# Three-pass products of the mixers: passes as the outer loop, PSUM banks as the inner one

**Trace summary.** How to read it: one execution, slowest core, us unless ns; L and a number is a source line. 1 busy time by engine, 2 the same in 40 slices (tenths; PEclk the granted TensorE clock), 3 DMA queues, 4 the chain that set the end, 5 groups by cost and what they waited for, 6 DMA issues and landing times.

```text
span 1786.0 us, 25430 instructions
## 1 busy us (share of the span) xinstructions
PE 1569.6 (88%) x9805; PEld 1067.7 (60%) x9805; DVE 731.3 (41%) x1143; ACT 423.4 (24%) x571; POOL 57.5 (3%) x82
## 2 busy tenths in 40 slices
PE   7999999998987788788799999999988887888775
PEld 7999999886433233333287988988854342344322
DVE  4544444444322223222264756657443322222223
ACT  5344343433000000000154334334320000000002
POOL 4010000100000000000011000000000000000000
PEclk9999999998998899889899999999989988988896
DMA  8545454458999999999944465465689999999996
GB/s 270 189 148 182 147 181 165 143 211 313 393 423 425 427 425 425 425 427 425 410 168 141 144 210 167 162 198 175 230 334 426 424 425 425 427 425 424 425 427 267
DMA packets 149418, 543.77 MB, mean 304 GB/s; under 512 B 8736, under 2 KB 25456, under 8 KB 116208
## 3 DMA queue, kind: packets, MB, share of 16 engines
q1 hardware_dynamic: 148448, 541.14, 78.0%
q0 software_dynamic: 912, 1.82, 0.4%
HBM read 540.83 MB, written 2.10 MB: 304 GB/s over the span
## 4 chain that ended last, share of the span: by engine, by line
PE 59%; DMA 29%; SPq 6%; DVE 3%; issue 1%; ACT 1%; DVEq 0%; ACTq 0%
PE psum_G L663 33%; DMA ring<-in_moe_w 29%; PE psum_S L663 16%; SPq L508 6%; PE psum_A L663 6%; PE psum_T L663 3%; DVE w_lo L407 1%; ACT w_hi L403 1%; DMA x<-in_x 0%; PE psum_A L670 0%; ACT squares L1141 0%; DVE x L1652 0%; DVE h L1898 0%; PE psum_T L899 0%; PE psum_T L670 0%
## 5 line engine op out<-in xcount | busy, mean ns | idle before, releaser
L663 PE MATMUL psum_A<-ring,arena 128*32 128x512 f32 x1984 | 301.1, 737 | 152.6 <-DMA ring<-in_moe_w 151.0
L407 DVE TENSOR_TENSOR w_lo<-ring,w_hi 128x2048 fp32r<-128x2048 f32 x126 | 289.1, 2298 | 289.4 <-ACT w_hi L403 285.2
L403 ACT CAST w_hi<-ring 128x2048 fp32r<-128x2048 f32 x128 | 244.1, 1908 | 244.7 <-PE psum_G L663 155.6
L663 PEld LDWEIGHTS psum_A<-ring,arena 128*32 128x32 f32 x1984 | 68.1, 122 | 330.5 <-issue 330.2
L1781 DVE COPY arena_two<-psum_A 128x512 f32<-128x512 f32 x64 | 44.2, 691 | 365.4 <-PE psum_A L663 365.0
L1811 DVE TENSOR_TENSOR x<-x,psum_S 128x512 f32<-128x512 f32 x128 | 88.0, 687 | 170.0 <-PE psum_S L663 170.0
L663 PE MATMUL psum_G<-xT_hi,w_hi 128*128 128x256 f32 x512 | 148.8, 291 | 0.9 <-DVE w_lo L407 0.9
L663 PE MATMUL psum_G<-xT_hi,w_lo 128*128 128x256 f32 x512 | 144.8, 283 | 0.0
L663 PE MATMUL psum_G<-xT_lo,w_hi 128*128 128x256 f32 x512 | 144.7, 283 | 0.0
L663 PE MATMUL psum_G<-ring,arena_two 128*32 128x512 f32 x1024 | 120.6, 613 | 18.9 <-DMA ring<-in_moe_w 18.9
L1323 ACT ACTIVATE arena<-psum_T 128x64 f32<-128x64 f32 x64 | 14.3, 223 | 505.0 <-PE psum_T L663 505.0
(11 more groups left out here) (241 smaller groups left out, 2099.9 us busy)
## 6 DMA issues: line engine op xcount, KB each, us to landing
ring<-in_moe_w SPq DMA_DIRECT2D x376, 1024.0 KB, 19.3
ring<-in_sb_w_in SPq DMA_DIRECT2D x48, 1024.0 KB, 5.0
ring<-in_ml_w_in SPq DMA_DIRECT2D x48, 1024.0 KB, 5.1
ring<-in_sb_w_out SPq DMA_DIRECT2D x16, 1024.0 KB, 4.9
ring<-in_ml_w_out SPq DMA_DIRECT2D x16, 1024.0 KB, 5.0
extra_one<-in_moe_w SPq DMA_DIRECT2D x4, 1024.0 KB, 8.0
extra_two<-in_moe_w SPq DMA_DIRECT2D x4, 1024.0 KB, 17.9
x<-in_x SPq DMA_DIRECT2D x2, 1024.0 KB, 5.9
```

Source lines behind the costliest of these rows:

```text
L403: act.copy(w_hi[:, slot_place(j), :], ring[:, slot_place(j), :]).then_inc(hi_made, 1)
L407: dve.tensor_tensor(w_lo[:, slot_place(j), :], ring[:, slot_place(j), :], w_hi[:, slot_place(j), :].bitcast(F32), ALU.subtract).then_inc(l ...
L663: return pe.matmul(dst, lhsT, rhs, start=start, stop=stop, skip_group_check=True)
```

**Starting point.**

| | us |
|---|---|
| runs, median of 3 | 1789.07 |
| the profiled execution's span, first to last instruction | 1786.0 |
| TensorE matmuls, busy | 1569.6 |
| TensorE weight loads, busy | 1067.7 |
| VectorE, busy | 731.3 |
| ScalarE, busy | 423.4 |
| products of layer 0's mixer | about 17 to 420 |
| products of layer 1's mixer | about 903 to 1300 |

**Task.**

```python
qkv = h @ w_in;  q, k, v = split(qkv, 3)             # layer 0, w_in 2048 x 6144
...
out = o @ w_out                                      # w_out 2048 x 2048
proj = h @ w_in;  q, k, v, o, i_raw, f_raw = split   # layer 1, w_in 2048 x 6160
...
out = (sigmoid(o) * hs) @ w_out
```

**Modification.** In `project` and `project_out` each product's three passes are taken apart. `product` and `product_turned` issue one pass n of a product; the loops go over the terms kk, then the passes n, then the banks (and, in layer 0's q and k, the halves of each bank, in the order G0 first half, G1 first half, G0 second half, G1 second half). So two neighbouring matmuls go to different banks. To allow this, both banks are begun ahead of a slot's first matmul, and both get their last matmul at the end of a chunk's last slot. The output's last slot keeps its order. The steps between are issued after pass 1 of a term where they were issued after half of its products.

```diff
-            def three(dst, rows, b, k, w, first, last_one):
...
-                mm(dst, hi[:, k, t], w_hi[:, w[0], w[1]], first, False)
-                mm(dst, hi[:, k, t], w_lo[:, w[0], w[1]], False, False)
-                return mm(dst, lo[:, k, t], w_hi[:, w[0], w[1]], False, last_one)
+            def product(n, dst, rows, b, k, w, first, last_one):
+                rows = rows[1 if n == 2 else 0][:, k, b * P:(b + 1) * P]
+                cols = (w_lo if n == 1 else w_hi)[:, w[0], w[1]]
+                return mm(dst, rows, cols, first and n == 0, last_one and n == 2)
+            def product_turned(n, dst, k, w, first, last_one):
+                cols = (w_lo if n == 2 else w_hi)[:, w[0], w[1]]
+                return mm(dst, cols, (xT_lo if n == 1 else xT_hi)[:, k, :], first and n == 0, last_one and n == 2)
...
                         for hd in range(MLG):
                             begin(hd)
-                            for kk in range(8):
+                        for kk in range(8):
...
+                            event(8 * j + kk)
+                            for n in range(HILO):
+                                for hd in range(MLG):
+                                    last = product_turned(n, psum[f"G{hd}"][:, (j // 2) * T:(j // 2 + 1) * T], k,
...
-                        for hd, kk in ((2 * n + m, kk) for n in range(2) for kk in range(4) for m in range(2)):
+                        for n in range(2):
+                            begin(n)
+                        for kk in range(4):
...
+                            event(8 * j + 2 * kk)
+                            for n in range(HILO):
+                                for hd in (0, 2, 1, 3):
...
+                                if n == 1:
+                                    event(8 * j + 2 * kk + 1)
...
                         for b in range(TB):
                             begin(b)
-                            for kk in range(4):
-                                k = (j % 4) * 4 + kk
-                                event(8 * j + 4 * b + kk)
-                                last = three(psum[group_bank(c, b)][:, :], (xT_hi, xT_lo), b, k,
+                        for kk in range(4):
+                            k = (j % 4) * 4 + kk
+                            event(8 * j + 2 * kk)
+                            for n in range(HILO):
+                                for b in range(TB):
+                                    last = product(n, psum[group_bank(c, b)][:, :], (xT_hi, xT_lo), b, k,
...
+                                if n == 1:
+                                    event(8 * j + 2 * kk + 1)
...
-                    for m, (kk, b) in enumerate(order):
+                    if j == len(OUT_ORDER) - 1:
+                        steps = [(kk, b, p) for kk, b in order for p in range(HILO)]
+                    else:
+                        steps = [(kk, b, p) for kk in range(4) for p in range(HILO) for b in range(TB)]
+                    for m, (kk, b, p) in enumerate(steps):
                         k = 4 * n + kk
-                        event(8 * j + m)
+                        if m % HILO == 0:
+                            event(8 * j + m // HILO)
```

More of the change, by code:

```diff
@@ L768, in gates_spread @@
                 mm(psum[bank][:, 0:T], selector[:, hd, :], g_m, True, True).then_inc(filled[bank], 1)
-            def three(dst, rows, b, k, w, first, last_one):
-                hi, lo = rows
-                t = slice(b * P, (b + 1) * P)
-                mm(dst, hi[:, k, t], w_hi[:, w[0], w[1]], first, False)
-                mm(dst, hi[:, k, t], w_lo[:, w[0], w[1]], False, False)
-                return mm(dst, lo[:, k, t], w_hi[:, w[0], w[1]], False, last_one)
[L778 to L782, removed]
+            def product(n, dst, rows, b, k, w, first, last_one):
[5 more added lines that the diff above has]
+                return mm(dst, cols, (xT_lo if n == 1 else xT_hi)[:, k, :], first and n == 0, last_one and n == 2)
             def project(layer, i, event):
@@ L801, in project @@
                             begin(hd)
-                            for kk in range(8):
[L803 to L812, removed]
+                        for kk in range(8):
+                            k = (j % 2) * 8 + kk
+                            if isinstance(i, int) and i == 0 and j < 2 and kk % 2 == 0:
+                                wait_turned(layer, (k // 2,))
+                            event(8 * j + kk)
+                            for n in range(HILO):
+                                for hd in range(MLG):
+                                    last = product_turned(n, psum[f"G{hd}"][:, (j // 2) * T:(j // 2 + 1) * T], k,
+                                                          (slot_place(j), slice(kk * FF + hd * P, kk * FF + (hd + 1) * P)),
+                                                          k == 0, k == KT - 1)
+                                    if k == KT - 1 and j == 3 and n == HILO - 1:
+                                        last.then_inc(filled[f"G{hd}"], 1)
@@ new lines, in project @@
+                            if isinstance(i, int) and i == 0 and c == 0 and kk % 2 == 0:
+                                wait_turned(layer, (k // 2,))
+                            event(8 * j + 2 * kk)
+                            for n in range(HILO):
+                                for hd in (0, 2, 1, 3):
+                                    bank = group_bank(c, hd // 2)
+                                    last = product_turned(n, psum[bank][:, (hd % 2) * T:(hd % 2 + 1) * T], k,
+                                                          (slot_place(j), slice(kk * COLS + hd * P, kk * COLS + (hd + 1) * P)),
+                                                          k == 0 and hd % 2 == 0, k == KT - 1)
+                                    if k == KT - 1 and hd % 2 == 1 and n == HILO - 1:
+                                        last.then_inc(filled[bank], 1)
+                                if n == 1:
+                                    event(8 * j + 2 * kk + 1)
@@ L831, in project @@
                             begin(b)
-                            for kk in range(4):
-                                k = (j % 4) * 4 + kk
-                                event(8 * j + 4 * b + kk)
-                                last = three(psum[group_bank(c, b)][:, :], (xT_hi, xT_lo), b, k,
-                                             (slot_place(j), slice(kk * COLS, (kk + 1) * COLS)), k == 0, k == KT - 1)
-                                if k == KT - 1:
-                                    last.then_inc(filled[group_bank(c, b)], 1)
+                        for kk in range(4):
[4 more added lines that the diff above has]
+                                    last = product(n, psum[group_bank(c, b)][:, :], (xT_hi, xT_lo), b, k,
+                                                   (slot_place(j), slice(kk * COLS, (kk + 1) * COLS)), k == 0, k == KT - 1)
+                                    if k == KT - 1 and n == HILO - 1:
+                                        last.then_inc(filled[group_bank(c, b)], 1)
+                                if n == 1:
+                                    event(8 * j + 2 * kk + 1)
                     if j % CSLOT != 3:
@@ L947, in project_out @@
                         order = [(kk, b) for b in range(TB) for kk in range(4)]
-                    for m, (kk, b) in enumerate(order):
-                        k = 4 * n + kk
-                        event(8 * j + m)
-                        last = three(psum[banks[b]][:, :], (o_hi, o_lo), b, k,
-                                     (slot_place(j), slice(kk * COLS, (kk + 1) * COLS)), k == 0, k == KT - 1)
-                        if k == KT - 1:
+                    if j == len(OUT_ORDER) - 1:
[3 more added lines that the diff above has]
+                    for m, (kk, b, p) in enumerate(steps):
+                        k = 4 * n + kk
+                        if m % HILO == 0:
+                            event(8 * j + m // HILO)
+                        last = product(p, psum[banks[b]][:, :], (o_hi, o_lo), b, k,
+                                       (slot_place(j), slice(kk * COLS, (kk + 1) * COLS)), k == 0, k == KT - 1)
+                        if k == KT - 1 and p == HILO - 1:
                             last.then_inc(filled[banks[b]], 1)
```

**Estimate beforehand.** TensorE was taken to bound the mixers, the only stage changed. To the median 1789.07 us it added 0 for bank alternation, 3.4 + 4.2 + 0.35 = 8.0 us for claims and fillings, 0 for moved steps: 1797.1 us, range 1793.5 to 1802.5.

**After the run.** The kernel needs nearly the same time, 0.49% more.

The changed kernel takes 1797.85 us (median of four runs, 1797.62 to 1798.23) against 1789.17 us of the kernel before (median of four, of which the forecast's 1789.07 had the first three): 1.0049 times as long, 95% interval 1.0037 to 1.0060. It is slower by 8.7 us; forecast were 8.0 us and 1797.1 us. The profiled execution took 1798.23 us, its span is 1796.5 us.

What follows compares the result with a forecast made beforehand.

Steps and rivals of the forecast that it cites:

- Part 1: Mixers' 4176 reordered matmuls: neighbours in different banks gain 0 per matmul; bounds -55.5 to +5.8 us.
- Part 2: Group boundaries and output starts: banks claimed together and filled together make TensorE wait, 8.0 us; bounds 6.2 to 8.4 us.
- TensorE follows 0.10 us after the end: Layer 1's boundaries: time from the end of ScalarE's second activation to TensorE's next matmul, within 1.41 us per boundary.
- upper bound of 8.4 us: Most the claims and fillings cost, if ScalarE takes its two activations one after the other at 0.69 us.
- the output's 2.7 us: Output chunks 0 to 2 fill b0 0.45 us later: forecast 0, at worst 6 x 0.45 = 2.7 us.
- Part 1's 5.8: Upper bound in us for the reordered matmuls, at +1.4 ns each.
- The lower bound: Least the claims and fillings cost: 6.2 us, layer 1's second activation costing no more than at the output, restarts free.
- Part 3: Steps between matmuls move by at most two matmuls (0.24 us): 0; first groups gain 0 to 0.3 us per layer.
- The 3.1 us: Time around the profile's span: span 1786.0 us, median of the runs 1789.07; forecast to stay.
- the faster case: Rival: alternation shortens the spacing of all 4176 matmuls, up to 55.5 us against 8.0 us of claims, 1741.6 us; chance 0.06.
- the claims were not hidden: No-change rival: boundaries not affected, or 1 to 2.8 ns saved per matmul about pays for claims; 1785.5 to 1792.6 us; chance 0.07.
- the clock: Rival, mixers: pauses at bank changes lower TensorE's clock from 1.00 to 0.89; at 1.2 GHz 88 us more, 1885 us; chance 0.02.

Runs made afterwards that it cites:

- e1: Changed kernel, but a group's slots 0 and 11 fill one bank after the other again, slot 0 claiming its second bank late: 1789.01 us against 1789.08, ratio 0.9998.
- e6: Kernel before, but layer 1's chunk 2 loads 64 stationary columns instead of 128 (output wrong): 96 of its matmuls take 22.08 us, 230.0 ns each.
- e2: Kernel before, old matmul order, but slot 0 of each chunk claims both banks ahead of its first matmul: 1796.65 us against 1789.08, ratio 1.0042.
- e3: Kernel before with old claims, but slot 11 goes product by product through both banks, so they fill nearly together: 1792.96 us against 1789.08, ratio 1.0018.
- e5: Changed kernel with layer 1's first score due at count 1, not 0: one run, 1796.53 us beside 1788.68 for the kernel before.
- e4: Kernel before, but the output's first slots of chunks 0 and 2 go bank by bank, second bank claimed late: 1787.88 us, ratio 0.9992; repeated 1788.02, 0.9994.
- e7: Kernel before with e4's late claims and layer 1's second join due at count 58, not 54: 1787.73 us against 1789.20, ratio 0.9992.

**Why the prediction was right.**

**Part 1 (0 per matmul).** Right. The spacing is 120.0 and 226.8 ns in the changed kernel, and e1, which alternates nearly everywhere, takes the same time as the kernel before. That neighbours in different banks already stood in the old trace, at no other spacing, was enough to forecast it. One argument for it was weak: the gates' 114.6 ns were put down to 40 stationary columns, and e6 shows that 64 columns instead of 128 do not make the spacing of 512-column matmuls smaller. The estimate of 45 us worked out from the formula of the Trainium skill (TensorE: Matmul & The Clock Gate, Back-to-back issue gap), which that section calls the gap of an isolated matmul, did not come: the excess over that formula is not a matter of banks here.

**Part 2 (claims and fillings).** Right in place and mechanism; e2 and e3 show both halves, and the idle times end with the emptying of G1, as the forecast said. The sizes: layer 0 1.12 us per boundary, measured 1.17; layer 1 1.41 us, measured 1.66; layer 1's output 0.35, measured 0.35. Too small was the term "TensorE follows 0.10 us after the end" for layer 1's boundaries: it was read at the output, and inside the loop TensorE goes on only 0.33 us after the end, with the score behind the claim; e5 moved the score, and 0.06 us were left. The idle time there, 1.41 us, is also above the 0.9 to 1.2 us given as a sign. The upper bound of 8.4 us had the activations' duration in it but not this, and the 8.8 us read from the trace lie above it. That the time is well inside the stated range is owed to other terms, the output's 2.7 us and Part 1's 5.8, which came to nothing; the range's upper end, 13.4 us, would not have held all three at once (8.4 + 2.7 leave 2.3 of the 5.8). The lower bound, by its own terms, is 3 x 1.05 + 3 x 0.99 = 6.1 and not 6.2 us.

**Part 3 (steps moved).** Right: an output slot of layer 0 takes 5.45 us before and after, and the whole output, from its first to its last matmul, 106.4 us before and after in layer 0 and 101.2 in layer 1; nothing of the 2.7 us came. Nor did the first groups gain: from the first product to chunk 2 layer 0 takes 46.6 us before and after, layer 1 51.6 and 51.9.

**From span to runs.** The 3.1 us were the difference between the median of the runs and the span of another execution. Where an execution's time stands beside its own span, 1.7 us lie around it (1798.23 and 1796.5). The forecast added a difference to the median, so nothing hung on it.

**Rivals.** No spacing fell, so the faster case was not there; the claims were not hidden; the clock stayed at its full level in the mixers (1.00 in both stretches above). So the rule of the Trainium skill on cycling through banks (TensorE: Matmul & The Clock Gate, A second HAM failure mode: psum-queue depth-cycling) did not show in this kernel. The slices of the earlier trace rows alone were too coarse to say so of the kernel before, since the tenth, with an 8, takes in the end of the first mixer and the start of the experts' stage; from 401.8 to 422.0 us the clock was 1.00.

**What to carry to other kernels.**

Before reordering matmuls for their banks, look for neighbours in the old trace that already differ in bank, and compare their starts: here the answer stood there. Then ask what the new order does to the two ends of an accumulation: when a bank is full, and when it is claimed again. Filling and claiming banks one after the other gives each of them the other's time to be emptied. Claiming them together puts the emptying of the last one on the path wherever the next user follows at once (0.94 us idle in layer 0 and 1.06 in layer 1 of e2). Filling them together as well added to that only where one engine empties both (1.41 us idle in layer 1; 0.94 as before in layer 0). A saving at one such claim is worth only as much as the next engine is early (e4, e7).

**What the runs showed of the hardware.**

Neighbouring fp32r matmuls into different PSUM banks followed each other as fast as into the same one: 120.0 ns at 256 columns and 226.8 at 512, with 120.0 and 226.7 in the order before. A step with three waits cost nothing visible in layer 1 while TensorE had matmuls ahead of it, but 0.2 to 0.3 us where it stood in the loop right behind a wait that stopped TensorE (0.33 us to the next matmul, against 0.11 at the output and 0.06 in e5). Two activations of 128 x 512 out of PSUM in a row take 1.26 us, not twice 0.69. Matmuls of 512 columns with 64 stationary columns were not closer together than with 128 but 3 ns further apart (230.0 against 226.7 ns), although a load took 135 instead of 188 ns.
